# Two-layer diffusion backbone on one core: VectorE splits every weight block, modulation in units of eight row tiles, norm statistics with tokens on partitions

## The chip, the cores and the metric

One NeuronCore of one Trainium2 chip. The time is the device time of one launch in microseconds (us). The kernel before was run three times: 2060.84, 2062.53 and 2064.39 us, median 2062.53. One further execution was profiled.

## What is computed

Two layers over 256 latent tokens and 256 context tokens, model width 1024, all in float32:

```python
mod = silu(cond) @ ada_w + ada_b          # 6 x 1024 columns, for latent and context, in each layer
h   = rms_norm(x, g) * (1 + scale) + shift
# layer 0: p = h @ w_in (1024 x 2560); Hyena long convolution on 768 channels (short conv, filter made by
#          a small sine network, FFT product), 2-D Fourier mix on 256; x += g1 * (y @ w_out)
#          x += g2 * ((silu(h @ wg) * (h @ wu)) @ wd)          # D_FF = 2816
# layer 1: p = h @ w_in (1024 x 2304); QK-norm, rotary, windowed attention plus context keys, gated short
#          convolution; x += g1 * (y @ w_out); then the top 2 of 8 experts (3584 wide), latent tokens only
```

The weights are 475 MB in float32, each read once. Of both latent and context tokens (T = 512 columns) layer 0 is computed whole; layer 1 needs context only for keys and values.

## The kernel before

**Layout.** Activations lie channels on partitions, tokens along the free side: `hhi`/`hlo` hold a [128 x 8 x 512] activation as two float32r parts (a rounded part and the remainder). A float32 product is three float32r matmuls: hi*hi, lo*hi, hi*lo (`three`, L524 to L528; in the experts `chunk_in` L976 to L978 and `down` L1006 to L1008).

**Weights.** Every weight is a block of 128 x 2048 floats (1 MB). SyncE loads the blocks in one fixed order into the ring `raw` of six slots (`load`, L459); block j goes to slot j mod 6 and waits until the slot's last user is done (`raw_free`). A split block is rounded by ScalarE to `whi` (`split` L1059, the copy L1057; three buffers, so it waits for `used` of the block three before), and the remainder `wlo = raw - whi` is made by VectorE (L1438), except in slot 5 (`POOL_SLOT`), where GpSimd makes it (`split` L1966, L1972). That second part frees the slot. 397 blocks are split: 10 of `w_in`, 4 of `w_out`, 33 of the dense SwiGLU (gate, up, down in 11 pairs of 256 hidden channels), 9 and 4 of the odd layer, 337 of the experts (8 rounds of 42 and one spare).

**Modulation blocks are plain**: TensorE reads `raw` itself. `modulation` (L537) multiplies silu(cond) as the 32-column stationary side by 512 weight columns in plain float32, at four column positions of the array in turn (L544). An even block has four row tiles of 512 columns, so two blocks make 512 columns of the result, there are 12 such units; ScalarE copies the bank to `rows`, and four matmuls with `pick` turn it to columns (`to_columns` L554, L558). The odd layer's modulation is spread over the SwiGLU loop: kinds `mod0`, `mod1`, `mod2` of 3, 3 and 2 row tiles, one of each per pair (`FFN_KINDS`), with `odd_columns` in each pair (L792) and `odd_modulation` on VectorE (L1673).

**The orders of the engines** are written out by hand, with semaphores between them; each engine works its list in order.
- Start (TensorE L600 to L629): filter network, modulation blocks 0 to 7 with `even_columns` 0 to 3, `filter_taps(0)`, `filter_spectrum(0)`, within it `filter_taps(1)` and `norm_mean(0)`, then `filter_spectrum(1)`, which reads the same buffers `hf`, `hb`, `hs`, `hd` and so waits until the first half has used them. `xin` (2 MB) is loaded on ScalarE's queue (L1083) ahead of the tables `dft`, `dft2` (L1085).
- `w_in` (TensorE L643 on): 10 blocks of two tiles, 48 matmuls of 512 columns each; behind each block one modulation block.
- Hyena (`forward`, `backward`, L660 to L691), with four more modulation blocks and three `even_columns`; `w_out`; norm; SwiGLU (L801 on, a hardware loop of ten pairs: gate, columns, mod0, down, mod1, up, mod2); norm; odd projection; attention (`scores` L870, `values` L882); odd `w_out`; norm; routing; the expert rounds (`round_of`, L961).

**A norm** (`norm_squares` L1115 on ScalarE, `sums` L1984 on GpSimd, `norm_mean` L620 on TensorE, `norm_root` L1122 on ScalarE, `norm_reciprocal` L1500 and `norm_dve` L1504 on VectorE, `norm_scale` L1127 on ScalarE): squares tile by tile, seven additions to one [128 x 512] sum, one matmul by the constant 1/1024 matrix that gives every partition the mean of each token, square root and reciprocal over 128 x 512, then per tile a product (L1525), hi (L1134), lo (L1515).

**A period of an expert round** is six blocks: two of gate, four transposes (`turn` L990), two of up, two of down, then a scatter (L952, L953) in four of the seven periods. The slot-5 block is the second gate block. VectorE also has `am` (L1930), `atlo` (L1920) and `macc` (L1914) in it.

Of the kernel before, what the change touches and what calls it, by code (L numbers as in the profile page):

```python
# [48 lines left out]
POOL_SLOT = 5  # L49

ADA, WIN, WOUT = 24, 10, 4
EARLY = 4
LATE = EARLY + WIN // 2
# [3 lines left out]
FFN_BODY = ["gate", "mod0", "down", "mod1", "up", "mod2"]  # L57
FFN_KINDS = ["gate", "up", "mod0", "mod1", "mod2"] + (FF_PAIRS - 1) * FFN_BODY + ["down", "mod0", "mod1", "mod2"]
MOD_TILES = {"mod0": range(0, 3), "mod1": range(3, 6), "mod2": range(6, 8)}
J_LATE = 2 * LATE + WIN  # L60
J_FFN = ADA + WIN + WOUT
J_BODY = J_FFN + 5
J_TAIL = J_BODY + 6 * (FF_PAIRS - 1)
J_OWIN = J_FFN + len(FFN_KINDS)
J_OWOUT = J_OWIN + OWIN
J_MOE = J_OWOUT + OWOUT
# [50 lines left out]
def win_at(b):  # L117

    return 2 * EARLY + 2 * b


def ada_at(i):


    if i < 2 * EARLY:
        return i
    if i < 2 * LATE:
        return win_at(i - 2 * EARLY) + 1
    return J_LATE + (0, 1, 2, 3, 7, 9)[i - 2 * LATE]


def wout_at(b):

    return J_LATE + (4, 5, 6, 8)[b]


def width_of(j):
    kind = FFN_KINDS[j - J_FFN] if J_FFN <= j < J_OWIN else ""
    return len(MOD_TILES[kind]) * CHUNK if kind in MOD_TILES else BLK


# [6 lines left out]
PLAIN = {ada_at(i) for i in range(ADA)} | {J_FFN + n for n, kind in enumerate(FFN_KINDS) if kind in MOD_TILES}  # L148


def order_of(j):
    return j - sum(i < j for i in PLAIN)


def build(nc, a, out):
    ctx = ExitStack()
    with ctx:
# [9 lines left out]
        wlo = sb("wlo", [P, SPLIT, BLK], F32R)  # L167
        hhi = sb("hhi", [P, KT, T], F32R)
# [9 lines left out]
        pick = sb("pick", [P, 2])  # L178
# [15 lines left out]
        hf = sb("hf", [P, 2, HALF], where=start)  # L194
        hb = sb("hb", [P, 2, HALF], where=start)
        hs = sb("hs", [P, 2, HALF], where=start)
        hd = sb("hd", [P, 2, HALF], where=start)
# [7 lines left out]
        sarg = ssum0[0:64, 0:L]  # L205
# [16 lines left out]
        rstd = sb("rstd", [P, T], where=norm)  # L222
# [87 lines left out]
        c_x = sem("c_x")  # L310
        c_filt = sem("c_filt")
# [18 lines left out]
        f_kcopy = sem("f_kcopy")  # L330
        f_l1 = sem("f_l1")
# [4 lines left out]
        n_root = sem("n_root")  # L336
        n_h = sem("n_h")
# [101 lines left out]
        dve_s = sem("dve_s")  # L439

        block = ctx.enter_context(nc.Block())

        def oin_free(n):

            if n < 6:
                return (v_copy, 1) if n == 1 else (q_raw, max(n, 1))
            return (s_gc, s_hx, s_y)[(n - 6) % 3], (n - 6) // 3 + 1

# [9 lines left out]
        def _(sp):  # L458
# [9 lines left out]
            for j in range(2 * EARLY):  # L468
                load(*block_at(j), a["w_ada"][j])
            for b in range(WIN):  # L470
                load(*block_at(win_at(b)), a["w_in"][b])
                load(*block_at(win_at(b) + 1), a["w_ada"][2 * EARLY + b])
            blocks = [(ada_at(i), a["w_ada"][i]) for i in range(2 * LATE, ADA)]
            blocks += [(wout_at(b), a["w_out"][b]) for b in range(WOUT)]
            for j, src in sorted(blocks, key=lambda block: block[0]):
                load(*block_at(j), src)


            def load_ffn(j, src, turn=0, per=0):
                n = width_of(j)  # L480
                load(*block_at(j, turn, per), src[:, 0:n], n)

            for j in range(J_FFN, J_BODY):
                load_ffn(j, a["w_ffn"][j - J_FFN])
            with sp.Fori(0, FF_PAIRS - 1) as r:
                for x in range(6):
                    load_ffn(J_BODY + x, at(a["w_ffn"], r * 6 + (J_BODY - J_FFN + x)), r, 6)
            for j in range(J_TAIL, J_OWIN):
                load_ffn(j, a["w_ffn"][j - J_FFN])
            for j in range(OWIN):  # L490
                load(*block_at(J_OWIN + j), a["w_oin"][j])
            for j in range(OWOUT):
                load(*block_at(J_OWOUT + j), a["w_oout"][j])
# [23 lines left out]
        def _(pe):  # L517
# [5 lines left out]

            def three(dst, w, x, start, stop):  # L524
# [8 lines left out]
            def weights(j, at):  # L533
                n = order_of(j) % SPLIT
                return whi[:, n, at:at + P], wlo[:, n, at:at + P]

            def modulation(j, tiles, bank, turn=0, per=0):  # L537

                slot, uses = block_at(j, turn, per)
                pe.wait_ge(raw_loaded[slot], uses * 16)  # L540
                for i, k in enumerate(tiles):
                    at = slice(i * CHUNK, (i + 1) * CHUNK)
                    g = 32 * (k % 4)
                    m = mm(ps[bank][g:g + 32, :], scond[:, 2 * k:2 * k + 32], raw[:, slot, at], start=(k < 4), stop=(k >= 4),  # L544
                           tile_position=(0, g))
                m.then_inc(raw_free[slot], 1)

            def even_modulation(i):
                c, h = i // 2, i % 2
                if c and h == 0:  # L550
                    pe.wait_ge(rows_made, c)
# [1656 lines left out]
```

## Time and profile before

| | before |
|---|---|
| median of three runs | 2062.53 us |
| profiled execution | 2063.07 us |
| its span, first to last instruction | 2061.2 us |
| TensorE busy | 1896.6 us, 92% |
| VectorE busy | 1282.9 us, 62% |
| ScalarE busy | 1013.2 us, 49% |
| GpSimd busy | 385.4 us, 19% |
| HBM read | 475.20 MB, 231 GB/s over the span |

The profiled execution lies within the three runs' spread; 1.87 us of it lie outside the span. The page gives busy time, which for matmuls is longer than what they cost, as their ends overlap: the start-to-start distance is what counts. The dense stages are `w_in` from 88.8 to 215 us, SwiGLU from 344 to 765 us and the expert rounds from 984 to 2050 us.

### The profile page before, as it was taken

What the parts mean: (1) busy time and instruction counts of PE and PEld (TensorE: products, weight loads), DVE (VectorE), ACT (ScalarE), POOL (GpSimd) and SP (SyncE); (2) the same over time, 40 slices, a digit from 0 to 9 for tenths busy, and PEclk for the clock granted to TensorE, in tenths of its full rate; (3) what the DMA queues carried; (4) which work ended last, traced back from release to release, by engine and by line L of the source; (5) the groups of instructions that cost most, each with busy time, mean ns of one, the idle gap of its engine ahead of it and who ended that gap; (6) DMA issues with size and microseconds to landing.
All of it is one profiled execution on the core that took longest, in us unless ns stands there. A gap on an engine that the chain in (4) does not pass through costs nothing.

```text
span 2061.2 us, 23927 instructions
## 1 busy us (share of the span) xinstructions
PE 1896.6 (92%) x8966; PEld 1492.0 (72%) x8966; DVE 1282.9 (62%) x1148; ACT 1013.2 (49%) x913; POOL 385.4 (19%) x138
## 2 busy tenths in 40 slices
PE   4899897999999987887899999999999999999997
PEld 1577785677777765776677777777787777777776
DVE  1544654233333357745777877777777787777776
ACT  1432323222221225343767666676676666666764
POOL 0100112001011021002122122222212222221221
PEclk8899998999999997996999999999999999999999
DMA  8244232333434333301789888888888889889894
GB/s 318 86 182 174 103 118 82 138 132 137 147 141 152 135 144 135 123 1 47 289 336 332 336 336 317 348 321 334 331 329 335 324 344 330 324 333 344 322 333 161
DMA packets 70281, 476.87 MB, mean 231 GB/s; under 512 B 7723, under 2 KB 9228, under 8 KB 16348
## 3 DMA queue, kind: packets, MB, share of 16 engines
q1 hardware_dynamic: 66864, 467.69, 60.6%
q0 software_dynamic: 1264, 4.20, 0.6%
q10 hardware_dynamic: 2108, 4.38, 0.6%
q8 instruction: 28, 0.46, 0.1%
q14 instruction: 17, 0.14, 0.0%
HBM read 475.20 MB, written 1.05 MB: 231 GB/s over the span
## 4 chain that ended last, share of the span: by engine, by line
issue 42%; PE 37%; POOL 11%; DVE 5%; ACT 2%; ACTq 1%; DMA 1%; POOLq 0%; DVEq 0%
POOL wlo L1972 11%; PE ps L526 10%; PE ps L527 10%; PE ps L528 10%; PE ps L544 2%; DMA dft<-c_dft 1%; DVE wlo L1438 1%; PE ps L897 1%; PE ps L558 1%; ACTq L1085 1%; PE ps L879 1%; ACT whi L1057 1%; DVE res L1695 1%; DVE rstd L1502 0%; DVE tmp L1586 0%
## 5 line engine op out<-in xcount | busy, mean ns | idle before, releaser
L1438 DVE TENSOR_TENSOR wlo<-raw,whi 128x2048 fp32r<-128x2048 f32 x328 | 824.8, 2537 | 238.1 <-ACT whi L1057 238.0
L1057 ACT ACTIVATE whi<-raw 128x2048 fp32r<-128x2048 f32 x397 | 755.8, 1917 | 231.6 <-PE ps L978 102.0
L1972 POOL TENSOR_TENSOR wlo<-raw,whi 128x2048 fp32r<-128x2048 f32 x69 | 318.7, 4618 | 1312.2 <-ACT whi L1057 1312.2
L976 PE MATMUL ps<-whi,ghi 128*128 128x512 f32 x896 | 365.6, 408 | 36.6 <-POOL wlo L1972 31.7
L977 PE MATMUL ps<-wlo,ghi 128*128 128x512 f32 x896 | 355.4, 397 | 0.0
L978 PE MATMUL ps<-whi,glo 128*128 128x512 f32 x896 | 355.2, 396 | 0.0
L526 PE MATMUL ps<-hhi,whi 128*128 128x512 f32 (+1 forms) x784 | 297.4, 379 | 24.0 <-DVE hlo L1515 13.8
L527 PE MATMUL ps<-hlo,whi 128*128 128x512 f32 (+1 forms) x784 | 290.3, 370 | 0.0
L528 PE MATMUL ps<-hhi,wlo 128*128 128x512 f32 (+1 forms) x784 | 289.5, 369 | 0.0
L976 PEld LDWEIGHTS ps<-whi,ghi 128*128 128x128 f32 x896 | 169.1, 189 | 92.5 <-POOL wlo L1972 52.5
L526 PEld LDWEIGHTS ps<-hhi,whi 128*128 128x128 f32 x784 | 152.3, 194 | 70.4 <-issue 41.4
L978 PEld LDWEIGHTS ps<-whi,glo 128*128 128x128 f32 x896 | 169.0, 189 | 41.1
L977 PEld LDWEIGHTS ps<-wlo,ghi 128*128 128x128 f32 x896 | 169.5, 189 | 35.0
L1006 PE MATMUL ps<-whi,athi 128*128 128x512 f32 x448 | 178.9, 399 | 0.0
L1007 PE MATMUL ps<-wlo,athi 128*128 128x512 f32 x448 | 177.6, 396 | 0.0
L1008 PE MATMUL ps<-whi,atlo 128*128 128x512 f32 x448 | 177.5, 396 | 0.0
L527 PEld LDWEIGHTS ps<-hlo,whi 128*128 128x128 f32 x784 | 152.5, 195 | 24.2 <-issue 1.5
L528 PEld LDWEIGHTS ps<-hhi,wlo 128*128 128x128 f32 x784 | 152.1, 194 | 24.4
L1057 ACT ACTIVATE ahi<-sil 128x512 fp32r<-128x512 f32 x22 | 13.5, 632 | 214.1 <-DVE sil L1668 214.1
L1660 DVE TENSOR_TENSOR facc<-facc,ps 128x512 f32<-128x512 f32 x88 | 60.4, 687 | 73.8 <-PE ps L528 73.8
L1006 PEld LDWEIGHTS ps<-whi,athi 128*128 128x128 f32 x448 | 84.3, 188 | 25.3 <-issue 7.3
L1008 PEld LDWEIGHTS ps<-whi,atlo 128*128 128x128 f32 x448 | 84.3, 188 | 20.5
(276 smaller groups left out, 1907.2 us busy)
## 6 DMA issues: line engine op xcount, KB each, us to landing
raw<-w_moe SPq DMA_DIRECT2D x337, 1024.0 KB, 5.5
raw<-w_ffn SPq DMA_DIRECT2D x33, 1024.0 KB, 6.6
raw<-w_ada SPq DMA_DIRECT2D x24, 1024.0 KB, 6.5
raw<-w_ffn SPq DMA_DIRECT2D x24, 768.0 KB, 4.6
raw<-w_in SPq DMA_DIRECT2D x10, 1024.0 KB, 7.0
raw<-w_oin SPq DMA_DIRECT2D x9, 1024.0 KB, 6.4
raw<-w_ffn SPq DMA_DIRECT2D x12, 512.0 KB, 4.4
raw<-w_out SPq DMA_DIRECT2D x4, 1024.0 KB, 4.9
```

Of the source, the lines that this page charges most:

```text
L526: mm(dst, w[0], x[0], start=start, stop=False)
L527: mm(dst, w[0], x[1], start=False, stop=False)
L528: return mm(dst, w[1], x[0], start=False, stop=stop)
L976: mm(ps[bank][:], ghi[:, k], w[0], start=(k == 0), stop=False)
L977: mm(ps[bank][:], ghi[:, k], w[1], start=False, stop=False)
L978: m = mm(ps[bank][:], glo[:, k], w[0], start=False, stop=(k == KT - 1))
L1006: mm(ps[4 + n][:], athi[:, f], w[0], start=(c == 0 and f == 0), stop=False)
L1007: mm(ps[4 + n][:], athi[:, f], w[1], start=False, stop=False)
L1008: m = mm(ps[4 + n][:], atlo[:, f], w[0], start=False, stop=(c == NCH - 1 and f == 3))
L1057: return nc.scalar.activation(dst, src, ACT.Copy, scale=scale)
L1438: vv.tensor_tensor(wlo[:, at % SPLIT, 0:n], raw[:, slot, 0:n], whi[:, at % SPLIT, 0:n].bitcast(F32), ALU.subtract).then_inc(raw_free[slot], 1)
L1972: gp.tensor_tensor(wlo[:, at % SPLIT, 0:n], raw[:, slot, 0:n], whi[:, at % SPLIT, 0:n].bitcast(F32), ALU.subtract).then_inc(raw_free[slot], 1)
```

## The change

The order of blocks is one list; POOL_SLOT and GpSimd's split are gone; modulation blocks hold one row tile of 2048 columns, eight of them a unit (`UNIT = KT = 8`), so 3 units in each layer in place of 12:

```diff
-POOL_SLOT = 5
+UNIT = KT
+FFN_KINDS = ["gate", "up"] + (FF_PAIRS - 1) * ["gate", "down", "up"] + ["down"]
+def _sequence():
+    seq = [("ada", i) for i in range(UNIT)]
+    for b in range(WIN):
+        seq += [("win", b), ("ada", UNIT + b)]
+    seq += [("ada", i) for i in range(UNIT + WIN, ADA)]
+    seq += [("wout", b) for b in range(WOUT)]
+    seq += FFN[0:2] + [("oda", i) for i in range(UNIT)] + FFN[2:]
+    seq += [("oin", 0), ("oin", 1)] + [("oda", i) for i in range(UNIT, 2 * UNIT)]
+    seq += [("oin", b) for b in range(2, OWIN)] + [("oout", b) for b in range(3)]
+    seq += [("oda", i) for i in range(2 * UNIT, 3 * UNIT)] + [("oout", 3)]
...
+            for n, name in enumerate(SEQ):
+                if n == 1:
+                    sp.dma_start(xin[:], a["xt"].rearrange("(k p) t -> p k t", p=P)).then_inc(c_x, 16)
+                load(*block_at(n), source(a, name))
...
+                for g in range(4):
+                    m = mm(ps[bank][32 * g:32 * g + 32, :], scond[:, 2 * k:2 * k + 32],
+                           raw[:, slot, g * CHUNK:(g + 1) * CHUNK], start=(k == 0), stop=(k == KT - 1),
+                           tile_position=(0, 32 * g))
...
+                for q in range(4):
+                    m = mm(ps[bank][:, at + 8 * q:at + 8 * q + 8], rows[:, unit % 2, q * P:(q + 1) * P], picks,
+                           start=True, stop=True)
```

The norm: six additions on GpSimd, one-column matmuls per 128 tokens, root and reciprocal over [128 x 4], a broadcast back by TensorE into PSUM, which VectorE's products then read:

```diff
+            def norm_mean(n, s, last, width, bank, at):
+                for j in range(width // P):
+                    tokens = slice(j * P, (j + 1) * P)
+                    mm(ps[bank][:, at + j:at + j + 1], s[:, tokens], mean[:, 0:1], start=True, stop=False)
+                    m = mm(ps[bank][:, at + j:at + j + 1], last[:, tokens], mean[:, 0:1], start=False, stop=True)
+            def norm_wide(n, width, bank):
+                for j in range(width // P):
+                    m = mm(ps[bank][:, j * P:(j + 1) * P], rinv[:, j:j + 1].to_broadcast([P, P]), ident[:],
...
+                vv.reciprocal(rinv[:, 0:width // P], root[:, 0:width // P]).then_inc(n_inv, 1)
...
-                                                    in1=rs[:, at], op0=ALU.mult, op1=ALU.mult)
+                                                    in1=ps[bank][:, at], op0=ALU.mult, op1=ALU.mult)
```

TensorE's start, with the filter's buffers doubled (`hf0`, `hf1` and so on), the eight squares in a buffer of their own (`xsq`), the column sums of the filter made by GpSimd (`filter_sums`), and the second spectrum behind the first `w_in` block:

```diff
+            even_modulation(0)
...
+            pe.wait_ge(c_tap, 32)
+            filter_taps(0)
+            even_modulation(1)
+            filter_taps(1)
+            pe.wait_ge(c_filt, 32)
+            filter_spectrum(0, (0, 1))
+            even_modulation(2)
+            filter_spectrum(0, (2,))
+            pe.wait_ge(c_even, 32)
+            norm_mean(0, ssum0, xsq[:, KT - 1], T, 7, 104)
+            even_modulation(3)
+            filter_spectrum(0, (3, 4))
+            norm_wide(0, T, 3)
+            for i in (4, 5, 6):
                 even_modulation(i)
+            pe.wait_ge(setup, 2)
+            filter_l1(0)
+            filter_l1(1)
+            even_modulation(7)
             even_columns(0)
```

Later stages on TensorE (one modulation block in front of each `w_in` block from the second on and one behind the last, one after each `backward`, one `even_columns` at the end of Hyena):

```diff
+            for i in (0, 1):
+                modulation("oda", i, 6)
+            norm_mean(1, ssum, sq[:, (KT - 1) % 2], T, 5, 0)
+            modulation("oda", 2, 6)
+            norm_wide(1, T, 4)
+            for i in range(3, UNIT):
+                modulation("oda", i, 6)
...
+            to_columns(3, 7, 0)
+            for pair in range(1, FF_PAIRS):
+                ffn_in("gate", pair, 0, ff_silu)
+                ffn_down(pair - 1)
+                ffn_in("up", pair, 2, ff_a)
+            ffn_down(FF_PAIRS - 1)
...
+            to_columns(4, 6, 0)
...
             scores(0)
             scores(1)
+            for i in range(2 * UNIT, 3 * UNIT):
+                modulation("oda", i, 7)
             for g in range(4):
                 values(g)
+                if g == 0:
+                    to_columns(5, 7, 0)
```

The second unit stands around the second of these norms as the first does. On VectorE the odd input blocks 0 and 1 are split within the last `add_down` (after tiles 2 and 7), `odd_mod(1)` stands right behind the products of that norm, `odd_mod(2)` behind the second `probabilities`; the third odd output block is split before the attention, the fourth in front of residual 4, the first expert block in front of residual 6 (before: after the routing):

```diff
+                if d in (2, KT - 1):
+                    through("oin", 0 if d == 2 else 1)
...
+            norm_dve(2, res, sq, 5, T, omod, 0)
+            odd_mod(1, 6)
...
+            through("oout", 2)
             dve.wait_ge(c_mask, 16)
...
+                if n == 4:
+                    through("oout", 3)
+                if n == 6:
+                    split(J_MOE, O_MOE)
...
-            split(J_MOE)
             with dve.Fori(0, NEXP) as r:
```

## Rows read from the trace of the kernel before

**Rows 1.** Windows: stretch, then busy us of PE, PEld, DVE, ACT, POOL; clock, DMA share, GB/s.
```profile
5.00:10.00 5.00, 0.47 (x1) 0.28 (x2) 0.00 (x0) 0.00 (x0) 0.00 (x0) 1.00 1.01 404
389.80:427.20 37.40, 37.40 (x172) 28.28 (x169) 12.75 (x15) 8.27 (x9) 4.62 (x1) 1.00 0.39 140
1300.00:1318.60 18.60, 17.98 (x82) 14.21 (x81) 14.79 (x8) 12.36 (x9) 4.56 (x2) 1.00 0.86 334
```
**Rows 2.** Timeline of an expert period: start us, us, engine, line, operation, count, [idle <- releaser].
```profile
1299.06 4.62 POOL L1972 TENSOR_TENSOR wlo<-raw,whi 128x2048 fp32r<-128x2048 f32 x1 [14.05 <-ACT whi L1057]
1302.72 0.39 PE L978 MATMUL ps<-whi,glo 128*128 128x512 f32 x1
1303.73 0.50 PE L976 MATMUL ps<-whi,ghi 128*128 128x512 f32 x1 [0.62 <-POOL wlo L1972]
1310.19 4.50 DVE L1438 TENSOR_TENSOR wlo<-raw,whi 128x2048 fp32r<-128x2048 f32 x2 [1.56 <-ACT whi L1057]
1317.71 4.60 POOL L1972 TENSOR_TENSOR wlo<-raw,whi 128x2048 fp32r<-128x2048 f32 x1 [14.04 <-ACT whi L1057]
```
**Rows 3.** Groups by line over the whole span: busy us, mean ns, idle before and its releasers.
```profile
L1438 DVE TENSOR_TENSOR wlo<-raw,whi 128x2048 fp32r<-128x2048 f32 x328 | 824.8, 2537 | 238.1 <-ACT whi L1057 238.0
L976 PE MATMUL ps<-whi,ghi 128*128 128x512 f32 x896 | 365.6, 408 | 36.6 <-POOL wlo L1972 31.7 <-DVE wlo L1438 4.9
```
**Rows 4.** Timeline of TensorE in the first SwiGLU pair of the loop.
```profile
387.99 0.95 PE L558 MATMUL ps<-pick,rows 128*128 128x2 f32 x8
388.87 1.06 PE L544 MATMUL ps<-raw,scond 128*32 128x512 f32 x6
413.33 1.05 PE L544 MATMUL ps<-raw,scond 128*32 128x512 f32 x4
```
**Rows 5.** Timeline of the start, up to the first matmul of `w_in`.
```profile
5.48 14.04 ACTq L1085 DMA_DIRECT2D dft<-c_dft  x1
22.03 1.28 ACT L1088 ACT_TABLE_LOAD   x1 [22.03 <-issue]
38.30 2.28 PE L573 MATMUL ps<-w,sred 64*128 64x384 f32 x3 [7.23 <-DMA dft<-c_dft]
63.56 3.35 DVE L1502 RECIPROCAL rstd<-rstd 128x512 f32<-128x512 f32 x1 [7.85 <-ACT rstd L1124]
88.75 0.50 PE L526 MATMUL ps<-hhi,whi 128*128 128x512 f32 x1 [1.71 <-DVE wlo L1438]
```
**Rows 6.** Timeline around the second and third norm, TensorE and VectorE.
```profile
335.02 2.08 PE L622 MATMUL ps<-ssum,mean 128*128 128x512 f32 x2 [7.93 <-POOL ssum L1990]
344.19 0.77 PE L526 MATMUL ps<-hhi,whi 128*128 128x512 f32 x1 [3.89 <-DVE hlo L1515]
766.17 1.89 DVE L1695 SCALAR_TENSOR_TENSOR res<-facc,emod,res 128x256 f32<-128x256 f32 x2
790.31 0.77 PE L526 MATMUL ps<-hhi,whi 128*128 128x512 f32 x1 [9.88 <-DVE hlo L1515]
```
**Rows 7.** Timeline of TensorE's waits from the odd projection to the first expert block.
```profile
840.52 2.07 PE L836 MATMUL ps<-qn,rot 128*128 128x512 f32 x2 [5.56 <-DVE qn L1714]
881.18 1.09 PE L890 MATMUL ps<-ident,sc 128*128 128x128 f32 x4 [5.83 <-DVE sc L1796]
933.93 0.55 PE L526 MATMUL ps<-hhi,whi 128*128 128x256 f32 x1 [4.10 <-DVE res L1638]
983.98 0.80 PE L976 MATMUL ps<-whi,ghi 128*128 128x512 f32 x1 [4.88 <-DVE wlo L1438]
```
**Rows 8.** Nearest operations for the new ones: groups by line, then two timeline rows of TensorE.
```profile
L1638 DVE SCALAR_TENSOR_TENSOR res<-ps,emod,res 128x256 f32<-128x256 f32 x16 | 6.8, 478 | 27.0 <-PE ps L528 27.0
L1525 DVE SCALAR_TENSOR_TENSOR sq<-res,gain,rstd 128x256 f32<-128x256 f32 x32 | 13.9, 481 | 0.5
...
86.01 0.58 PE L596 MATMUL ps<-ones,hf 128*128 128x1 f32 x4
885.57 1.06 PE L897 MATMUL ps<-pt,vpad 128*128 128x128 f32 x8
```

More of the change, by code:

```diff
@@ L145, in block_at, with source @@
     return j % RAW, (uses + turn * (per // RAW) if per else uses)
-PLAIN = {ada_at(i) for i in range(ADA)} | {J_FFN + n for n, kind in enumerate(FFN_KINDS) if kind in MOD_TILES}
-def order_of(j):
-    return j - sum(i < j for i in PLAIN)
+def source(a, name):
+    kind, i = name
+    if kind in ("gate", "up", "down"):
+        return a["w_ffn"][FFN.index(name)]
+    return a[{"ada": "w_ada", "oda": "w_oda", "win": "w_in", "wout": "w_out", "oin": "w_oin", "oout": "w_oout"}[kind]][i]
 def build(nc, a, out):
@@ L747, in four_tiles, with project_out @@
                             m.then_inc(used if n % 2 else done, 1)
-            def project_out(blocks, order, width, base, ready, between=None):
+            def project_out(blocks, order, width, base, ready):
                 four_tiles(blocks[0:2], order, 4 * (width,), (m_ready, ready), o_ps)
@@ L776, in ffn_in, with ffn_down @@
                     for k in range(KT):
-                        m = three(ps[bank + q][:], weights(j, k * 256 + q * P), hidden(k, T), k == 0, k == KT - 1)
+                        m = three(ps[bank + q][:], weights((kind, pair), k * 256 + q * P), hidden(k, T),
+                                  k == 0, k == KT - 1)
                 m.then_inc(used, 1)
-            def ffn_down(j, turn, pair, per):
-                wait_block(j, turn, per)
+            def ffn_down(pair):
+                wait_for("down", pair)
@@ L790, in ffn_down @@
+                    m = three(ps[4 + d % 3][:], weights(("down", pair), D + d * P), (ahi[:, 1], alo[:, 1]), False, True)
                     m.then_inc(used if d == KT - 1 else ff_d, 1)
-            def odd_columns(pair):
-                pe.wait_ge(ff_added, 8 * pair + 4)
-                to_columns(6, 0, 0, pair + (ADA // 2 + 1))
-            def odd_modulation(j, kind, turn=0, per=0):
-                modulation(j, MOD_TILES[kind], 7, turn, per)
-            four_tiles((J_FFN, J_FFN + 1), range(KT), 4 * (T,), (n_ready, range(9, 17)), ff_in)
@@ new lines, in _ @@
+            to_columns(3, 7, 0)
[4 more added lines that the diff above has]
+            ffn_down(FF_PAIRS - 1)
+            pe.wait_ge(oa_read, 1)
+            for i in (0, 1):
+                modulation("oda", UNIT + i, 7)
+            norm_mean(2, ssum, sq[:, (KT - 1) % 2], T, 4, 0)
+            modulation("oda", UNIT + 2, 7)
+            norm_wide(2, T, 5)
+            for i in range(3, UNIT):
+                modulation("oda", UNIT + i, 7)
@@ L1112, in filter_copy, with norm_squares @@
                 copy(kf[:, m, h * HALF:(h + 1) * HALF], ps[4 + n % 2][:, 0:HALF]).then_inc(f_kcopy, 1)
-            def norm_squares(n, src, ready, sqb, width, tiles=range(KT)):
+            def norm_squares(n, ready, width, tiles=range(KT)):
                 for d in tiles:
@@ L1775, in _ @@
             vv.tensor_tensor(hlo[:, 4:8, 0:L], ysc[:], hhi[:, 4:8, 0:L].bitcast(F32), ALU.subtract).then_inc(m_ready, 1)
+            through("oout", 2)
             dve.wait_ge(c_mask, 16)
@@ L2020, in _ @@
                 gp.memset(facc[:, 2 * i:2 * i + 2], 0.0).then_inc(ff_added, 1)
-            until(J_FFN + 7)
-            with pool.Fori(0, FF_PAIRS - 1) as r:
-                for x in range(2, 8, 2):
-                    split(J_BODY + x, r, 6)
-            done[0] = J_TAIL + 2
-            until(J_OWIN)
-            sums(2, sq, ssum, T)
-            until(J_OWIN + 2)
+            sums(2, lambda d: sq[:, d % 2], ssum[:], T)
             pool.wait_ge(res_done, 16)
```

700 lines of the change are left out of this document (284 added, 416 removed).

## The prediction

> **What bounds the kernel now.** I read the windows first, for the engine that is full in each stage. SwiGLU and the experts, three quarters of the time, have TensorE busy for 37.4 of 37.4 us and 17.98 of 18.6 [rows 1], at granted clock 1.00, the higher level (2.4 GHz). There, whatever TensorE executes or waits for counts in full. VectorE has 14.8 of 18.6 us in an expert period, DMA a share of 0.86 at 334 GB/s: near, not full.
>
> Then the timeline of one expert period, for what interrupts TensorE. GpSimd starts a split every 18.65 us and needs 4.60 for it, where VectorE makes two in 4.50 [rows 2]. The next matmul starts 1.01 us after the last, "idle 0.62 <- POOL wlo". The groups by line say the same of the whole: of 36.6 us of waits in front of L976, 31.7 are GpSimd's, 4.9 VectorE's [rows 3]. So VectorE's splits come in time and GpSimd's don't.
>
> In SwiGLU nobody is late, but TensorE does modulation inside the loop: between 388.87 and 413.33 lie two modulation blocks and two weight blocks [rows 4]. A modulation block (four matmuls) takes 0.99 us from start to start, so a weight block takes (24.46 - 1.98)/2 = 11.24 us, 0.234 per matmul. Columns take 388.87 - 387.99 = 0.88.
>
> The start is a chain with idle engines: ScalarE's queue is held for 14.04 us by the issue of a table behind `xin`, its first work is at 22.03, TensorE waits for that table until 38.30, and `w_in` begins at 88.75 [rows 5]. The norms are chains too [rows 6], with TensorE idle 7.9 and 9.9 us in one piece. Last, single waits: 5.56, 5.83, 4.10 and 4.88 us [rows 7].
>
> **The change, part by part.** Gains are negative.
>
> **Experts.** The stall per period is 1.01 - 0.234 = 0.78 us, and the matmul after it is 0.1 us late as well: 0.87. It occurs in six of a round's seven periods (the down block in slot 5 is in time), 48 times: -42; some periods without a scatter have 1.07 us of idle in place of 0.62, so -44. Bounds: 31.7, the idle alone, and 48 x 1.07 = 51. What must hide now is 2.25 us more of VectorE per period: 14.8, of which some is stretched by GpSimd (mean split 2.54 against 2.25, [rows 3, 2]), becomes about 6 x 2.25 + 3 x 0.7 = 15.6 of 17.8. A buffer is free when TensorE ends block n; rounding takes 1.9, the split 2.3, with 0.3 of signals: 4.5 us, while TensorE has 2 x 12 x 0.234 = 5.6 us in blocks n+1 and n+2. `am` and `atlo` run mostly while ScalarE rounds; at the first down block nearly no slack is left (rounded late, behind `athi` and silu), and it is in time before as well. I take no new stall.
>
> **SwiGLU.** Removed from each of ten pairs: 0.88 + 3 x 0.99 = 3.85, so -38.5; the fp32 weight work stays. Its cover: splits have 33.5 us for three blocks. The last pair still waits some 3 us for its activation, which the blocks before hid only partly: -0.5. VectorE's `odd_mod(0)` now stands before the first activation and waits for the columns: +0.5. Sum -38.5.
>
> **Where the 24 odd blocks go.** Eight stand around the norm after `w_out`. From TensorE's last matmul of `w_out` (326.0, one modulation block before the 327.1 at which the 7.93 us of idle begins) to 344.19 it is 18.2 us before [rows 6]. After: two blocks 2.0, beside which residual and last square end; mean 16 passes of one column, four per 0.45 [rows 8]: 1.8; root and reciprocal of four numbers some 0.5 beside a third block, 1.0; broadcast eight passes 1.06 [rows 8]; five blocks 5.0, beside which the first tiles are made. Sum 10.9, -7.3. TensorE isn't idle any more, so its first matmuls should not run at the low level (0.77 us for 0.39, [rows 6, 2]): -1.7. Together -9. Four blocks are loaded ahead, two more when the split of `gate` and `up` frees their slots, the last two when the first two are used, 9 us before their turn. Bounds of the part: -4 (both last loads late) to -11.
>
> Around the next norm the chain is longer: VectorE needs 0.68 + 1.89 us per tile while GpSimd adds (the row of 766.17; 0.88 when it doesn't), and now splits one more block after tile 2: +2.6. The shorter statistics give -5. But blocks 5 to 7 of the unit are loaded behind the split after tile 7 and SyncE takes its waits in order: 3 MB at about 400 GB/s [rows 1] is 8 us, about the time at which the first tiles are ready. So it begins within 1 us of before; only the warm start (-2.3) counts: -3. Bounds -10 and +5.
>
> The third unit stands between the scores and the values. Before, `values` begin at 881.18 after 5.83 us of idle [rows 7]. After: `through("oout", 2)` puts 1.9 us of rounding and 2.3 of a split before the first maxima, +3.5; then eight blocks, of which the last two are loaded only when the first two are used, some 5 to 7 us: 9.5 us in place of 5.8: +3.5; columns and `odd_mod(2)` +1. Sum +8, bounds +3 and +13. It comes back in part: the 4.10 us wait for the third output block goes, and the low clock behind it (-6.5).
>
> **Odd projection.** `odd_mod(1)` waits for columns that stand behind the first two blocks, and the split of block 2 is queued behind it on VectorE: TensorE then waits 0.9 + 0.3 + 2.3 = 3.5 us. Against it, the 5.56 us wait at 840.52 lies behind a VectorE write that GpSimd's split stretched by 4 us: -4. With the split itself moved to VectorE I take -2 in all; bounds -5, +4.
>
> **Last norm and first expert block.** Statistics -1.8. The first expert block is split long before, but the second is rounded only after the routing: of the 4.88 us wait [rows 7] some 1.7 go. With the 6.5: -10.
>
> **Start and `w_in`.** The load before the first `w_in` block is 8.4 MB of modulation, 2.1 of `xin`, 2.2 of tables, 1.0 of weights: 34 us at 404 GB/s, the floor. ScalarE's queue has no `xin` ahead of the tables; I take them 4 us earlier, 34.3. From 38.30 to 88.75 it is 50.5 us; of these go the second half of the filter (about 15), three of four column sets (3) and the full-width root, reciprocal and mean (3): 29 remain, `w_in` begins at 63. Its first block is now paced by VectorE's norm tiles: 13 us in place of 12.8. Then the second spectrum, 20 passes of 384 columns: 2.28/3 = 0.76 each at the low clock [rows 5], half at the high: 7. Nine blocks 101, ten modulation blocks 10, columns 1. End: 63 + 13 + 7 + 112 = 195 against 215: -20. Bounds: -12 (tables no earlier, chain keeps half of its waits) to -28. Hyena has two more modulation blocks and two column sets less, `w_out` one block less inside: -1.
>
> **Operations that the trace doesn't show.** The product reading the broadcast from PSUM: 478 ns where an input is in PSUM, 481 from SBUF [rows 8]: no difference, 0. By the Trainium skill (VectorE: DVE Perf Modes, the section on the TRN2 errata) a PSUM source has 120 cycles of fixed cost against 58, some 65 ns for each; an estimate by that page adds up to 3.6 us for the 56 products. Broadcast weights and one-column matmuls: between 0.11 and 0.76 us a pass; I take the rows of the same width. GpSimd's filter sums lie beside modulation.
>
> Sum: -44 - 38.5 - 9 - 3 + 8 - 2 - 10 - 20 - 1 = -119.5, from 2063.07 (1.87 us of it outside the span, and 0.5 above the median of the three runs): 1943.6, say **1943**.
>
> **Rivals.** (A) Slower than before: VectorE becomes the bound of the experts. If each taken-over split is paid whole, a period is 18.65 - 0.87 + 2.54 = 20.3 us, 56 of them +93, against -75 elsewhere: 2081. It needs VectorE to have more than 20 us of work or waits per period; its 15.6 speak against it, its waits between orders a little for it. 2%.
>
> (B) Transfers bound the experts. A period moves 6.29 MB; in 17.8 us that is 353 GB/s, now it is 337. If 337 is the most, nothing is won there: 1987. For it: a DMA share of 0.86 already. Against it: 404 GB/s at a share of 1.01 in the first microseconds, with the same 1 MB blocks queued [rows 1]. 5%. The Trainium skill (DMA: Bandwidth & Descriptors, the section Bandwidth) measures 341 GB/s for one transfer of 1 MB; an estimate by it gives a period of 18.4 us and 1977. The trace disagrees where several are in flight, as they are here.
>
> (C) VectorE's splits are late by half of GpSimd's stall: 44 becomes 22, 1965. 12%.
>
> (D) The odd units stand in the open: each gap waits for its loads 7 us more: 1964. 13%.
>
> (E) The change doesn't do at the start what it says: tables land no earlier, and the chain keeps most of its waits: 1961. 13%.
>
> (F) Better: units hide wholly, the attention pays 3 in place of 8, the start is at its bound: 1926. 10%.
>
> **The numbers.** My forecast has 45%. The range 1922 to 1974 takes in C to F and leaves out A, B and coincidences of D with E. A measurement can tell 0.2%, 4 us. Only A is above 2067; with 2% for cases that I don't see, faster is 0.96, same 0.01, slower 0.03.
>
> **What would show it.** Expert periods of 17.8 us, no wait above 0.2 in front of an expert block, VectorE's split 2.29 on average; SwiGLU pairs of 33.5; `w_in` from 63 and to 195; a third-unit gap of about 9 us before the values; a new wait of some 3 us behind the first two odd input blocks. Wrong if VectorE is busy over 17 us of a period, if TensorE waits for `raw` in the experts, or if the units take over 15 us each.

## The result, and the profile after

The changed kernel takes 1978.17 us (median of four runs, 1976.96 to 1980.77), the kernel before 2062.71 (2060.84 to 2064.39): a ratio of 0.9592, 95% interval 0.9575 to 0.9609. Faster, but by 84.5 us and not by 119.5; 1978 lies 4 us outside the range that was given.

The profiled execution took 1980.77 us, span 1978.9. Between the two profiled executions are 82.3 us, and they can be placed by TensorE's own timeline: for each stage, from its first matmul to the next one's (us).

| stage | before | after | change | forecast |
|---|---|---|---|---|
| start, `w_in` | 214.9 | 188.2 | -26.7 | -20 |
| hyena, `w_out` | 111.1 | 110.2 | -0.9 | -1 |
| norm 1 and the first two blocks | 42.5 | 34.2 | -8.2 | -9 |
| SwiGLU, second `gate` to last `down` | 396.9 | 402.7 | **+5.9** | **-38.5** |
| norm 2 | 25.0 | 24.8 | -0.2 | -3 |
| odd projection | 76.8 | 72.9 | -3.9 | -2 |
| its end to the first values | 14.1 | 23.7 | +9.6 | +8 |
| values | 36.9 | 37.0 | 0 | 0 |
| output, last norm, to the experts | 65.9 | 54.9 | -11.0 | -10 |
| experts, to the end | 1077.2 | 1030.2 | -47.0 | -44 |

One row explains the miss: of the 37.2 us that are missing, SwiGLU alone lacks 44.4, and the other rows give some back.

The groups by line come first, as [rows 3] did (busy us, mean ns, idle before and its releasers):
```profile
L1397 DVE TENSOR_TENSOR wlo<-raw,whi 128x2048 fp32r<-128x2048 f32 x397 | 903.0, 2289 | 166.1 <-ACT whi L1045 165.2
L964 PE MATMUL ps<-whi,ghi 128*128 128x512 f32 x896 | 359.2, 401 | 1.7 <-DVE glo L1855 1.6
L510 PE MATMUL ps<-hhi,whi 128*128 128x512 f32 (+1 forms) x784 | 299.7, 382 | 45.1 <-DVE wlo L1397 45.0
```
The expert matmul L964 has 1.7 us of waits where it had 36.6, and VectorE's split is down from 2537 to 2289 ns. But L510, the matmul of every dense stage, now waits 45.1 us, all of it for VectorE's split; before, as L526, it was 24.0, of which 6.1 for a split:
```profile
L526 PE MATMUL ps<-hhi,whi 128*128 128x512 f32 (+1 forms) x784 | 297.4, 379 | 24.0 <-DVE hlo L1515 13.8 <-DVE wlo L1438 6.1 <-DVE res L1638 4.1
```
So the wait did not go, it moved.

The windows show where: one SwiGLU pair, one expert period (columns as in [rows 1]).
```profile
616.64:654.35 37.71, 34.73 (x146) 28.10 (x145) 14.79 (x15) 7.73 (x7) 0.00 (x0) 0.95 0.24 85
979.73:997.44 17.71, 17.71 (x82) 14.33 (x80) 15.28 (x10) 12.38 (x8) 0.00 (x0) 1.00 0.93 360
```
The expert period is 17.71 us, 17.8 was forecast, and TensorE is full. The pair has lost all its modulation and still takes 37.71 us (37.40 in [rows 1]); TensorE is busy for only 34.73 of it, at a granted clock of 0.95. The timeline of that pair, TensorE, then ScalarE and VectorE:
```profile
627.41 0.40 PE L512 MATMUL ps<-ahi,wlo 128*128 128x512 f32 x1
630.79 0.53 PE L510 MATMUL ps<-hhi,whi 128*128 128x512 f32 x1 [2.98 <-DVE wlo L1397]
631.88 0.63 PE L510 MATMUL ps<-hhi,whi 128*128 128x512 f32 x1
```
```profile
617.80 3.72 ACT L1045 ACTIVATE whi<-raw 128x2048 fp32r<-128x2048 f32 x2
```
```profile
618.23 0.69 DVE L1619 TENSOR_TENSOR facc<-facc,ps 128x512 f32<-128x512 f32 x1 [6.19 <-PE ps L512]
...
627.84 0.69 DVE L1619 TENSOR_TENSOR facc<-facc,ps 128x512 f32<-128x512 f32 x1 [0.69 <-PE ps L512]
628.45 4.49 DVE L1397 TENSOR_TENSOR wlo<-raw,whi 128x2048 fp32r<-128x2048 f32 x2
```
No engine is short of time here. ScalarE has the `up` block, the first of its two, rounded by about 619.7. VectorE is idle for 6.19 us before the first addition and half of the time between additions. Yet its split of `up` starts at 628.45, behind the eighth addition, which can't run before TensorE has ended the `down` block; TensorE then stands for 2.98 us, and the matmuls behind that come 0.43 us apart for a while in place of 0.23. In the kernel before, this very block lay in GpSimd's slot; its timeline of GpSimd, and of VectorE at the end of the additions:
```profile
391.24 4.62 POOL L1972 TENSOR_TENSOR wlo<-raw,whi 128x2048 fp32r<-128x2048 f32 x1 [52.71 <-ACT whi L1057]
```
```profile
401.43 0.69 DVE L1660 TENSOR_TENSOR facc<-facc,ps 128x512 f32<-128x512 f32 x1 [0.70 <-PE ps L528]
402.04 2.28 DVE L1438 TENSOR_TENSOR wlo<-raw,whi 128x2048 fp32r<-128x2048 f32 x1
```
GpSimd had no additions in its queue, so it split `up` from 391.24 on, while the `down` block ran. VectorE's own next split started at 402.04, when TensorE was about to begin `up`.

The start, answering [rows 5]: ScalarE's two tables are issued in 1.03 us, and the first projection begins at 57.94, not 88.75.
```profile
5.00 1.03 ACTq L1069 DMA_DIRECT2D dft<-c_dft  x2
```
```profile
57.94 0.79 PE L510 MATMUL ps<-hhi,whi 128*128 128x512 f32 x1 [6.47 <-DVE wlo L1397]
339.71 0.79 PE L510 MATMUL ps<-hhi,whi 128*128 128x512 f32 x1 [6.26 <-DVE wlo L1397]
755.82 1.07 PE L528 MATMUL ps<-raw,scond 128*32 128x512 f32 x8 [1.91 <-DMA raw<-w_oda]
758.33 1.94 PE L528 MATMUL ps<-raw,scond 128*32 128x512 f32 x8 [1.44 <-DMA raw<-w_oda]
782.42 0.58 PE L510 MATMUL ps<-hhi,whi 128*128 128x256 f32 x1 [2.48 <-DVE wlo L1397]
841.20 3.67 PE L861 MATMUL ps<-kpad,qt 128*128 128x512 f32 x8 [3.18 <-DVE sc L1733]
852.45 1.28 PE L528 MATMUL ps<-raw,scond 128*32 128x512 f32 x8 [2.29 <-DMA raw<-w_oda]
854.93 1.93 PE L528 MATMUL ps<-raw,scond 128*32 128x512 f32 x8 [1.20 <-DMA raw<-w_oda]
```
These are TensorE's other waits that are new or longer (the one of 6.26 us was 4.41 before), and most of them are a matter of order too: four end with VectorE, four with loads of an odd unit's last blocks.

### The profile page after: what moved, and what is told of

It reads as the page before. It is cut to its first block, busy times and chain, and to the rows that moved or that the text cites. A ratio compares the mean times of both kernels' runs of the same rounds, so it can differ in the third digit from the quotient of the medians.

```text
span 1978.9 us, 23035 instructions
## 1 busy us (share of the span) xinstructions
PE 1860.8 (94%) x8862; PEld 1491.1 (75%) x8862; DVE 1335.1 (67%) x1207; ACT 1001.9 (51%) x895; POOL 75.2 (4%) x71
## 3 DMA queue, kind: packets, MB, share of 16 engines
q10 hardware_dynamic: 1068, 2.29, 0.4%
## 4 chain that ended last, share of the span: by engine, by line
PE 89%; DVE 6%; issue 1%; DMA 1%; ACT 1%; POOL 0%; ACTq 0%; SPq 0%; DVEq 0%
PE ps L510 11%; PE ps L964 11%; PE ps L966 10%; PE ps L965 10%; PE ps L512 10%; PE ps L511 10%; PE ps L994 5%; PE ps L995 5%; PE ps L996 5%; DVE wlo L1397 2%; PE ps L932 2%; PE ps L528 1%; PE ps L982 1%; DMA raw<-w_oda 1%; PE ps L567 1%
## 5 line engine op out<-in xcount | busy, mean ns | idle before, releaser
L1397 DVE TENSOR_TENSOR wlo<-raw,whi 128x2048 fp32r<-128x2048 f32 x397 | 903.0, 2289 | 166.1 <-ACT whi L1045 165.2
L964 PE MATMUL ps<-whi,ghi 128*128 128x512 f32 x896 | 359.2, 401 | 1.7 <-DVE glo L1855 1.6
L510 PE MATMUL ps<-hhi,whi 128*128 128x512 f32 (+1 forms) x784 | 299.7, 382 | 45.1 <-DVE wlo L1397 45.0
L511 PE MATMUL ps<-hlo,whi 128*128 128x512 f32 (+1 forms) x784 | 294.6, 376 | 0.0
L512 PE MATMUL ps<-hhi,wlo 128*128 128x512 f32 (+1 forms) x784 | 294.4, 375 | 0.0
L510 PEld LDWEIGHTS ps<-hhi,whi 128*128 128x128 f32 x784 | 154.4, 197 | 84.8 <-DVE wlo L1397 49.6
L964 PEld LDWEIGHTS ps<-whi,ghi 128*128 128x128 f32 x896 | 169.3, 189 | 38.2 <-issue 1.8
L995 PEld LDWEIGHTS ps<-wlo,athi 128*128 128x128 f32 x448 | 84.4, 188 | 17.3
```

Of the source, the lines that this page charges most:

```text
L964: mm(ps[bank][:], ghi[:, k], w[0], start=(k == 0), stop=False)
L995: mm(ps[4 + n][:], athi[:, f], w[1], start=False, stop=False)
L1397: vv.tensor_tensor(wlo[:, at % SPLIT], raw[:, slot], whi[:, at % SPLIT].bitcast(F32), ALU.subtract).then_inc(raw_free[slot], 1)
```

## The experiments

All times are of the whole kernel; runs with an interval were timed against the kernel before, the others are of a single execution.

### One order in the SwiGLU loop (up_first)

```
@@ ScalarE
-                through("down", r)
+                through("up", r + 1)
                 act.wait_ge(used, ORDER["gate", r + 1] + 1)
                 silu(r * 2 + 2)
-                through("up", r + 1)
@@ VectorE
-                through("down", r)
+                through("up", r + 1)
                 add_down(r, ORDER["down", r] + 1)
-                through("up", r + 1)
```

> The changed kernel with one order turned round in the SwiGLU loop: ScalarE rounds and VectorE splits the next `up` block before VectorE adds the eight `down` tiles, not after. Theory Q (the 2.98 us wait in each pair is a queue: the split stands behind the last addition, which waits for TensorE's last `down` matmul): the wait goes wholly, and the low clock behind it, so pairs of 33.6 us in place of 37.7, ten of them -40: 1938 us. Rival R (VectorE and ScalarE have too little time in a pair for three blocks and the activation): the wait moves in front of `gate` or `down`, pairs stay above 36.5 us, 1965 or more. Rival M (the modulation between the blocks was needed as cover): a wait of about 1 us stays per pair, 1950.

Measured: 1929.29 us (1928.65 to 1929.63), ratio to the kernel before 0.9353, interval 0.9337 to 0.9369; 48.9 us less than the changed kernel. The window of a pair, columns as in [rows 1]:
```profile
615.05:647.86 32.81, 32.81 (x145) 27.03 (x144) 14.79 (x15) 7.73 (x7) 0.00 (x0) 1.00 0.28 97
```
VectorE does the same 14.79 us of work, in the same number of instructions; only the order differs. Theory Q holds, R and M fall: no wait is left between the blocks. The wait had cost 37.71 - 32.81 = 4.90 us a pair, 2.98 standing and 1.92 behind it, nearly all of that at the lower clock (1.2 GHz, matmuls 0.43 us apart). I expected 4.1: the block without interruptions takes 0.228 us a matmul, where I had taken 0.234 from [rows 4].

### GpSimd splits `up` again (gpsimd_up)

```
@@ VectorE, split()
+                if j < J_MOE and SEQ[j][0] == "up" and SEQ[j][1] > 0:
+                    return
@@ GpSimd, between the memsets of facc and the sums of norm 2
+            for pair in range(1, FF_PAIRS):
+                at = ORDER["up", pair]
+                slot = block_at(AT["up", pair])[0]
+                pool.wait_ge(hi_made, at + 1)
+                gp.tensor_tensor(wlo[:, at % SPLIT], raw[:, slot], whi[:, at % SPLIT].bitcast(F32),
+                                 ALU.subtract).then_inc(raw_free[slot], 1)
```

> The changed kernel with GpSimd splitting the `up` blocks of pairs 1 to 10 again, at the same place of ScalarE's order, and VectorE all others. Theory Q: GpSimd's 4.6 us run beside the `down` block, which takes 11.2 us, so the split is ready before TensorE wants it: pairs of 33.6 us, 1939 us. Rival R (too little time on VectorE and ScalarE): about half of the wait stays, 1958. Rival M: a wait of about 1 us stays per pair, 1950.

Measured: 1928.75 us (1928.47 to 1929.12), ratio 0.9351, interval 0.9335 to 0.9366.
```profile
618.29 4.65 POOL L1972 TENSOR_TENSOR wlo<-raw,whi 128x2048 fp32r<-128x2048 f32 x1 [28.17 <-ACT whi L1045]
```
The instruction is twice as long on this engine (4.65 us for 2.29) and the kernel is 49 us faster: it is the queue that mattered, not the engine's speed. The pair starts are the same as in up_first within 0.1 us. What GpSimd cost in the experts, where its split was on the path, it does not cost here, with 11 us of cover.

### The kernel before with all splits on VectorE (before_vec)

```
-POOL_SLOT = 5
+POOL_SLOT = -1
```

> The kernel before with nothing changed but the engine of every split: all on VectorE, none on GpSimd. It measures two terms of the sum alone. Both theories: experts -45, periods of 17.8 us, and the 5.56 us wait in the odd input blocks shrinks by 4. In SwiGLU, theory Q: the `up` split now starts behind the last addition, 3 us after the `down` block ends, of which a modulation block hides 1: a new wait of 2 us and 0.6 of low clock per pair, +26, in all 2040 us. Rival M (the split's place is harmless as long as modulation stands in the loop): pairs stay at 37.3 us, in all 2014 us.

Measured: 2046.49 us (2044.74 to 2049.07), ratio 0.9922, interval 0.9905 to 0.9939. The window of a pair and its wait, then the window of the first pair:
```profile
430.32:471.40 41.08, 39.00 (x171) 29.42 (x168) 14.94 (x16) 8.18 (x9) 0.00 (x0) 0.96 0.37 128
```
```profile
444.84 0.50 PE L526 MATMUL ps<-hhi,whi 128*128 128x512 f32 x1 [2.08 <-DVE wlo L1438]
```
```profile
390.79:430.32 39.53, 37.45 (x171) 28.28 (x169) 14.94 (x16) 8.21 (x9) 0.00 (x0) 1.00 0.38 133
```
So this one part of the change, made alone, wins 41.5 us in the experts (1035.7 from their first matmul to the end of the span, 1077.2 before) and loses 34.3 in SwiGLU (397.5 from the first to the last `down`, 363.2 before). Theory Q holds. The wait of 2.08 us is as expected; what follows it was priced too low, at 0.6 us: eight of the ten pairs are some 3.7 us longer than before, of which 1.6 is the clock. In the other two the wait is the same, the granted clock stays at 1.00, and the pair is 2.2 us longer. A modulation block between `down` and `up` hides some 1 us of the wait (2.08 us here, 2.98 in the changed kernel) and no more. The odd input blocks take 68.6 us in place of 76.8. Their wait of 5.56 us is 1.60 here, the 4 us expected; most of the other 4.2 us is the clock (granted 1.00 in the 10 us from this wait's end, 0.83 before).

### Loads and an order behind SwiGLU (norm2_seq)

```
-    seq += [("oin", 0), ("oin", 1)] + [("oda", i) for i in range(UNIT, 2 * UNIT)]
+    seq += [("oda", i) for i in range(UNIT, UNIT + 2)] + [("oin", 0), ("oin", 1)]
+    seq += [("oda", i) for i in range(UNIT + 2, 2 * UNIT)]
@@ VectorE
+            through("oin", 2)
             odd_mod(1, 6)
```

> The changed kernel with two orders turned round behind SwiGLU. The first two modulation blocks of the second odd unit are loaded ahead of the first two odd input blocks, and VectorE splits input block 2 ahead of the columns' bias addition. Theory L (TensorE's waits of 1.9 and 1.4 us among the unit's last five blocks are loads that stand behind the split after the last residual tile): they go, the input blocks start 21.5 us after the last `down` block in place of 24.8. Theory Q (the 2.48 us wait behind the first two input blocks is a queue on VectorE): it goes with the low clock behind it, the nine input blocks take 68 us in place of 72.9. Together 1970 us. Rival C (norm tiles, not loads, set the start of the input blocks): they start 24 us or more after `down`, 1975 or more.

Measured: 1972.54 us. The two load waits are gone, and so is the one of 2.48 us: the input blocks start 21.1 us after the last `down` block (734.6 to 755.7) and take 67.2 us, against 24.8 and 72.9. Theories L and Q hold; profiled run against profiled run it is -8.2 us. Some 3 of the 5.7 us of the input blocks are not the edit's, though: in five later runs that left this place alone they took 69.9 us as well, with a milder clock in the first block and behind the same wait. Of the 3.7 us in front of the input blocks the edit's share is 1.4 to 2.7: in the same five runs the input blocks start 22.5 to 23.8 us after the last `down` block, with 1.4 to 2.3 us of load waits where the profiled changed kernel had 3.35.

### Odd blocks between the scores (attn_between)

```
             scores(0)
+            for i in range(2 * UNIT, 2 * UNIT + 3):
+                modulation("oda", i, 7)
             scores(1)
-            for i in range(2 * UNIT, 3 * UNIT):
+            for i in range(2 * UNIT + 3, 3 * UNIT):
                 modulation("oda", i, 7)
```

> The changed kernel with the first three of the eight odd modulation blocks between the first and the second set of scores, where TensorE waits 3.2 us. Theory L (the values start late since the unit's last two loads wait for its first two blocks to be used): these are used 6.9 us earlier, the waits of 2.3 and 1.2 us go, and the softmax ends last: values start 18 us after the first scores in place of 22.5, total 1974 us. Rival V (VectorE's split of the third output block ahead of the maxima sets it): values start no earlier than 21 us after the first scores, total 1977.

Measured: 1973.98 us, values 18.8 us after the first scores (830.2 to 849.0), 22.5 in the changed kernel. The 3.7 us gained did not come as theory L had it:
```profile
837.03 3.67 PE L861 MATMUL ps<-kpad,qt 128*128 128x512 f32 x8 [0.46 <-DVE sc L1735]
844.06 1.07 PE L528 MATMUL ps<-raw,scond 128*32 128x512 f32 x8 [0.65 <-DMA raw<-w_oda]
847.98 1.06 PE L528 MATMUL ps<-raw,scond 128*32 128x512 f32 x8 [2.85 <-DMA raw<-w_oda]
```
The load waits are 0.65 + 2.85 us, as long as the 2.29 + 1.20 of the changed kernel. What went is TensorE's wait for VectorE in front of the second scores, 0.46 us where it was 3.18: the three modulation blocks stand in it. SyncE shows what the loads wait for now:
```profile
836.58 1.28 SPq L466 DMA_DIRECT2D raw<-w_oda  x3
```
The last three loads of the unit are issued together, when VectorE's split of the third output block (834.27 to 836.55) frees its slot; in the changed kernel the last two were issued only after the first two blocks had been used (at 845.93 and 846.79). So the unit's loads and the place of that split are one matter. I had expected the softmax to be the bound of this run; it was not, as a load still comes last. The other 3 of the 6.8 us by which this run is shorter than the profiled one of the changed kernel are those of the input blocks just named.

### The third output block behind the odd unit (attn_order)

```
-    seq += [("oin", b) for b in range(2, OWIN)] + [("oout", b) for b in range(3)]
-    seq += [("oda", i) for i in range(2 * UNIT, 3 * UNIT)] + [("oout", 3)]
+    seq += [("oin", b) for b in range(2, OWIN)] + [("oout", b) for b in range(2)]
+    seq += [("oda", i) for i in range(2 * UNIT, 3 * UNIT)] + [("oout", 2), ("oout", 3)]
@@ ScalarE and VectorE, before the scores' first copy and the maxima
-            through("oout", 2)
+            through("oout", 1)
@@ both, after odd_rows(2) and after the gains of norm 2
+            through("oout", 2)
```
TensorE does two of the unit's blocks between the scores.

> The changed kernel with the third output block loaded, rounded and split behind the third odd unit, and two of the unit's blocks between the first and the second scores. If both the load waits and the split ahead of the maxima delay the values (theory L and V together), values start 15.5 us after the first scores, against 22.5 in the changed kernel and 18.8 with three blocks between alone: 1971 us. If only loads matter (L alone): 18.5 or more, 1974. Rival: the third output block comes late for its projection, a wait of over 2 us stands in it, and nothing is won: 1975 or more.

Measured: 1969.89 us, values 15.0 us after the first scores (830.8 to 845.8), and none of TensorE's eight modulation blocks waits; the values wait 0.54 us for the softmax. So of the 9.6 us that this part had cost, 7.5 were the place of one split and of the loads behind it. What each would be worth alone no run shows. In the runs that left this place alone the values came 23.7 to 24.2 us after the first scores, not 22.5, so the orders are worth somewhat more than these differences.

### The input back on ScalarE's queue (xin_act)

```
@@ SyncE
-                if n == 1:
-                    sp.dma_start(xin[:], a["xt"].rearrange("(k p) t -> p k t", p=P)).then_inc(c_x, 16)
@@ ScalarE, ahead of the two filter tables
+            act.dma_start(xin[:], a["xt"].rearrange("(k p) t -> p k t", p=P)).then_inc(c_x, 16)
```

> The changed kernel with one start-up transfer put back: the input is issued from ScalarE's queue ahead of the two filter tables, as before, not from SyncE's. Theory H (the issue of the table behind the input holds ScalarE's queue, and this held the whole start): ScalarE's first work moves from 6 to about 20 us, the first spectrum from 29.5 to 40, and the first input projection from 57.9 to about 66: 1987 us. Rival W (modulation's loads bound the start whatever the queue): the first projection stays within 2 us of 57.9, 1979.

Measured: 1995.0 us; the first projection starts at 73.4, 15.5 us later.
```profile
5.64 16.32 ACTq L1068 DMA_DIRECT2D dft<-c_dft  x2
22.05 1.28 ACT L1071 ACT_TABLE_LOAD   x1 [22.05 <-issue]
```
Theory H holds, at nearly twice the expected size. The two issues that took 1.03 us take 16.32 behind `xin`, and ScalarE's first work moves from 6.12 to 22.05.

### All these orders in one kernel (all_orders, all_orders_2)

up_first, norm2_seq and attn_order, and two more:
```
@@ gate 1: ScalarE behind odd_rows(0), VectorE ahead of odd_mod(0, 7) and the first activation
+            through("gate", 1)
@@ win 0: ScalarE ahead of even_rows(0), VectorE ahead of even_mod(0)
+            through("win", 0)
```

> The orders of up_first, norm2_seq and attn_order together, and two more of the same kind: the split of the second `gate` block ahead of the first activation, and the split of the first `w_in` block ahead of the norm's tiles. From 1929 us of up_first: the odd input stage -8, the attention -7, the 6.3 us wait in front of the second `gate` block down to 1 us and its low clock gone, -6, and the first `w_in` matmul 3.5 us earlier: 1904 us. If queues are not what binds there (the rivals of those runs), 1920 or more.

Measured: 1907.01 us (1906.74 to 1908.04), ratio 0.9244, interval 0.9231 to 0.9256. The second `gate` block follows the columns with no wait. But the first projection starts at 57.64, only 0.3 us earlier. VectorE and GpSimd show why:
```profile
45.89 2.48 DVE L1401 TENSOR_TENSOR wlo<-raw,whi 128x2048 fp32r<-128x2048 f32 x1 [5.74 <-ACT whi L1048]
```
```profile
46.31 2.92 POOL L1943 TENSOR_TENSOR hf<-hf,hb 128x384 f32<-128x384 f32 x1
```
The split now runs while GpSimd adds the filter's last sum. That sum took 0.99 us in the changed kernel and takes 2.92 here, and the L1 norm, the last modulation block and the columns wait for it. The Trainium skill says that it can be so (GPSIMD Engine Reference, Key points: GpSimd shares its SBUF interfaces with VectorE, with contention when VectorE has two inputs in SBUF); the trace agrees, at 1.93 us for the one and 0.19 for the other. all_orders_2 tests it:
```
@@ VectorE
+            dve.wait_ge(f_sums, 2)
             through("win", 0)
@@ TensorE
+            for i in (0, 1):
+                modulation("oda", UNIT + i, 7)
             ffn_down(FF_PAIRS - 1)
-            for i in (0, 1):
-                modulation("oda", UNIT + i, 7)
```

> The kernel of all_orders with two more edits. First: VectorE's early split of the first `w_in` block waits until GpSimd has finished the filter sums. In all_orders these two ran at once, GpSimd's last sum took 2.92 us in place of 0.99, the last modulation block and the columns behind it came 2.1 us later, and the first projection started at 57.6, where 54.4 was expected. If that contention is why, it starts at 54.5 to 55; if the norm's tiles bound it anyway, it stays within 1 us of 57.6. Second: the first two blocks of the second odd unit stand between the last `up` and the last `down` block, where TensorE waits 2.8 us for the activation. They can't shorten that wait, but the clock behind it should stay at its higher level: the last `down` block, 15.1 us from its first to its last matmul, takes 13.5 or less, and 2 us of modulation leave the chain behind it, where TensorE waits for the residual in any case. Together 1902 us; 1906 if neither holds.

Measured: 1901.64 us (1900.52 to 1903.98), ratio 0.9217, interval 0.9204 to 0.9230.
```profile
46.23 0.99 POOL L1944 TENSOR_TENSOR hf<-hf,hb 128x384 f32<-128x384 f32 x1
```
```profile
47.26 2.29 DVE L1401 TENSOR_TENSOR wlo<-raw,whi 128x2048 fp32r<-128x2048 f32 x1 [7.18 <-POOL hf L1944]
```
The sum is back at 0.99, and an added wait of VectorE brings the projection to 54.66, as expected (54.5 to 55). The last `down` block, with two modulation blocks in front of it, takes 13.7 us in place of the 15.1 of all_orders (13.5 or less was expected). That this is the edit's doing is not shown. The windows of the block in all_orders, in all_orders_2 and in the changed kernel:
```profile
664.02:679.12 15.10, 13.40 (x52) 9.96 (x56) 11.91 (x16) 5.29 (x6) 5.66 (x3) 0.89 0.01 2
661.29:675.00 13.71, 11.80 (x48) 8.75 (x48) 11.82 (x16) 5.30 (x6) 5.64 (x3) 1.00 0.56 220
721.73:735.44 13.71, 11.80 (x52) 8.82 (x56) 11.81 (x16) 5.31 (x6) 5.64 (x3) 1.00 0.22 76
```
The changed kernel has 13.71 us too, at a granted clock of 1.00, behind the bare wait of 2.82 us, and so have up_first and gpsimd_up; five other runs with the same bare wait have 14.9 to 15.1. Of the 5.4 us between the two kernels, the start explains 3.0. This is the fastest version: 161 us below the kernel before, some 77 below the changed one, with the same arithmetic.

## Why the prediction was right, and where it failed

**SwiGLU, -38.5: the step that failed.** The text priced the removal rightly, if low: with the splits in time the loop is 43.0 us shorter than before (up_first, first to last `down`: 320.2 against 363.2; pairs of 32.81 where 33.5 were forecast). What it left out is whose queue the `up` split enters. "Its cover: splits have 33.5 us for three blocks" counts VectorE's capacity, which was never short. It does not ask what is queued in front of the split on the new engine, although the same text asks that for `odd_mod(1)` in the odd projection and finds the wait there (3.5 us forecast, 2.48 measured, with a lower clock behind it). The row that tells it is GpSimd's at 391.24, beside VectorE's last addition at 401.43: the split had been done before the additions ended. [rows 4] has TensorE's rows alone. 2.98 us and the clock behind it, in ten pairs, are 49 us, which is the whole miss and more. No rival named it: A asked only whether VectorE is full, and C, splits that come late, was priced for the experts alone.

**Experts, -44: right**, by rows 2 and 3. -47.0 in the changed kernel, -41.5 in before_vec; the 5.5 us between them are no wait, in 917 us TensorE does 4237 matmuls in the one and 4213 in the other, and why stays open. Period, full TensorE and VectorE's 2.29 came out. Rival A has nothing for it (15.3 us of VectorE in 17.7), C neither. **Rival B** falls: 348 GB/s are moved over 917 us of the experts, at 17.7 us a period.
```profile
970.00:1887.00 917.00, 917.00 (x4237) 747.81 (x4236) 784.88 (x485) 656.18 (x461) 0.00 (x0) 1.00 0.92 348
```
The Trainium skill (DMA: Bandwidth & Descriptors, Bandwidth) measures 341 GB/s for one transfer of 1 MB; taken as the rate of a whole period it would have given 18.4 us, an estimate. With several transfers in flight the trace shows more.

**Start and `w_in`, -20: right in sign and too small, by two errors that partly cancel.** "I take them 4 us earlier" was the whole value of the queue; xin_act shows 15.5. The rest of the chain gave 15.3 of the 30.8 us up to the first projection, where 21.75 were forecast. The first projection was forecast at 63 and came at 57.94, the end of `w_in` at 195 and came at 188.2. Rival E falls.

**Norm 1, -9: right** (-8.2): from `w_out` to the first block 12.15 us, 10.9 forecast, and the first matmuls run at the higher clock. **Norm 2, -3:** -0.2. The late loads were foreseen ("blocks 5 to 7 of the unit are loaded behind the split after tile 7"), and the start "within 1 us of before" came; norm2_seq takes the 3.35 us of load waits out. The -2.3 for the warm start belong to the first input block, and most of them are missing in this execution: its first 24 matmuls take 6.2 us, 6.9 before, 4.3 in up_first. **Odd projection, -2:** -3.9. The -4 for the stretched VectorE write counted the wait alone: before_vec gains 8.2 us there, clock included. With the new wait behind the columns 6.9 are left in five later runs and 3.9 in the profiled one of the changed kernel. **Attention, +8: right in size** (+9.6). The load waits (3.49 us) and the wait behind the split (3.18) both stand in the trace as forecast, and attn_order removes both together; neither was tested alone. **Output and last norm, -10:** -11.0. Rival D is so far true that the units do stand in the open at two of three places, for 3.4 and 3.5 us of load waits (1.91 + 1.44, 2.29 + 1.20), not 7.

**The product from PSUM, 0: right.** It takes 478 ns (x32) and took 481 from SBUF. The estimate by the Trainium skill (VectorE: DVE Perf Modes, the section on the TRN2 errata), 65 ns more for a PSUM source, does not show in this trace.

So the range failed on one omitted wait, not on a sum of small ones: had SwiGLU come out at -38.5, the other rows together would have given 1936. That this lies near the forecast of 1943 is in part luck: inside the start, a term 11.5 us too small and one 6.4 us too large offset each other.

## What to carry to other kernels

When work moves to another engine, don't only add up its busy time: place the instruction in the new engine's program order, and look at what the instruction in front of it waits for. If that is the very engine that needs the result, the wait is paid in full, however idle the new engine is; before the change, the old engine's separate queue is the thing that hides it. And a stage that runs in a loop deserves this check first, since one order there was worth 49 us and all the others together 28.

## What the hardware showed that I had not expected

- A wait of 2.98 us of TensorE costs 4.90: the matmuls behind it run at the lower clock (0.43 us apart in place of 0.23) and cost 1.92 more. In before_vec a wait of 2.08 us costs some 3.7 in eight pairs and 2.2 in two, where the clock stays at 1.00.
- The issue of two filter tables held ScalarE for 16.32 us behind the input on the same queue, and for 1.03 us without it.
- GpSimd and VectorE slow each other unequally: 0.99 to 2.92 us for GpSimd's sum, 2.29 to 2.48 for VectorE's split beside it.
- The clock behind one and the same wait isn't the same in every run: behind 2.82 us in front of the last `down` block it stayed at 1.00 in three kernels and averaged 0.89 in five, 13.7 us against some 15. A difference of this size between two profiled executions is no proof of an edit's effect.
